# Four of eight V rows on VectorE instead of two, in a diffusion layer with expert lookup

## The diff under test

`BY_PE` goes from 6 to 4: of each eight V rows TensorE takes the first four and VectorE the other four (384 each instead of 576 and 192). VectorE also waits for its own weights, and ahead of a tile's first side row for the fold of the tile before. ScalarE makes 384 diagonal matrices instead of 576.

```diff
-BY_PE = 6
+BY_PE = 4
...
                 self.wait_row(ve, v)
                 buf, k = self.column(v)
                 w, row = self.weight[:, buf, k:k + 1], self.ring[:, v.n % RING, :]
+                ve.wait_ge(self.weight_done, 8 * v.order + v.k // 16 + 1)
                 if v.k == BY_PE:
+                    if v.order:
+                        ve.wait_ge(self.folded, 2 * v.order)
                     o = ve.tensor_scalar(self.side[:], row, w, None, ALU.mult)
```

## The computation

```python
q = (xc @ wq).reshape(PEER_CHUNK, PEER_HEADS, 2, PEER_DQ // 2)
s1 = jnp.einsum('chd,hnd->chn', q[:, :, 0], k1).astype(jnp.float32)
s2 = jnp.einsum('chd,hnd->chn', q[:, :, 1], k2).astype(jnp.float32)
v1, i1 = lax.top_k(s1, PEER_TOPK)
v2, i2 = lax.top_k(s2, PEER_TOPK)
...
sc, pos = lax.top_k(cand, PEER_TOPK)
eidx = jnp.take_along_axis(cidx, pos, axis=-1)
gate = jax.nn.softmax(sc, axis=-1)
act = jax.nn.gelu(jnp.einsum('cd,chkd->chk', xc, u[eidx]).astype(jnp.float32), approximate=False)
return jnp.einsum('chk,chkd->cd', (gate * act).astype(xc.dtype), v[eidx])
```

## Baseline

| | before |
|---|---|
| time, median of 3 runs | 3683.4 us (3682.38 to 3684.04) |
| time of the profiled execution | 3677.49 us |
| its span | 3675.7 us |
| TensorE busy | 2622.4 us (71%) |
| VectorE busy | 2046.3 us (56%) |
| ScalarE busy | 629.9 us (17%) |
| GpSimd busy | 1720.0 us (47%) |
| moved by DMA | 951.74 MB, mean 259 GB/s |
| of that the gathers | 805.40 MB |
| granted TensorE clock | 0.836 |

### Profiler output for the unedited kernel

One profiled execution on the slowest core, in us unless ns is written; L12 is line 12 of the kernel. 1 busy time (PEld: TensorE's weight loads), 2 busy tenths in 40 slices (PEclk: granted clock), 3 DMA queues, 4 the chain that ended last, 5 costly groups with the idle time before them and its releaser, 6 DMA issues. The chain is left out here.

```text
span 3675.7 us, 36460 instructions
## 1 busy us (share of the span) xinstructions
PE 2622.4 (71%) x12787; PEld 1425.7 (39%) x12787; DVE 2046.3 (56%) x4588; ACT 629.9 (17%) x1501; POOL 1720.0 (47%) x1562
## 2 busy tenths in 40 slices
PE   6876875569786987766567786668668855566666
PEld 2623652227443545422134343117447532222222
DVE  1124449956566755898346666111345399756664
ACT  1113111112132211111011211012132111101001
POOL 0000016866544744778567677200000068777775
PEclk8887887879887998888779898879659878888888
DMA  5241148999876977999889899623001289999998
GB/s 182 80 159 34 49 154 301 345 349 359 287 246 225 342 284 270 351 337 344 333 315 374 320 364 365 232 109 124 24 3 49 80 300 342 354 408 407 408 409 337
DMA packets 313339, 951.74 MB, mean 259 GB/s; under 512 B 27694, under 2 KB 86197, under 8 KB 312776
## 3 DMA queue, kind: packets, MB, share of 16 engines
q0 software_dynamic: 221184, 805.40, 59.0%
q1 hardware_dynamic: 90374, 141.34, 11.2%
q10 hardware_dynamic: 1602, 2.67, 0.2%
HBM read 948.16 MB, written 1.05 MB: 258 GB/s over the span
## 5 line engine op out<-in xcount | busy, mean ns | idle before, releaser
L1692 PE MATMUL expert_sum<-expert_rows,diag 128*128 128x512 f32 x2304 | 1236.1, 679 | 494.7 <-DMA expert_rows<-in_peer_v,experts 435.3
L1666 POOL DMA_INDIRECT expert_rows<-in_peer_u,experts x768 | 858.5, 1118 | 891.1 <-DVE experts L1554 439.0
L1666 POOL DMA_INDIRECT expert_rows<-in_peer_v,experts x768 | 851.7, 1109 | 414.0 <-issue 208.7
L1692 PEld LDWEIGHTS expert_sum<-expert_rows,diag 128*128 128x128 f32 x2304 | 462.9, 214 | 1138.7 <-DMA expert_rows<-in_peer_v,experts 634.1
L1742 DVE CUSTOM_DVE_ANT_0 expert_rows<-expert_rows,H 128x1024 f32<-128x1024 f32 x512 | 618.6, 1223 | 236.7 <-DMA expert_rows<-in_peer_u,experts 218.1
L1742 DVE CUSTOM_DVE_ANT_0 expert_rows<-expert_rows,mix 128x1024 f32<-128x1024 f32 x256 | 308.4, 1223 | 111.5 <-DMA expert_rows<-in_peer_u,experts 84.2
L551 PE MATMUL z_ps<-HT,w_in_ring 128*128 128x256 f32 x1184 | 271.1, 390 | 52.0 <-DMA w_in_ring<-in_w_in 52.0
L1759 DVE SCALAR_TENSOR_TENSOR side_sum<-expert_rows,weight,side_sum 128x1024 f32<-128x1024 f32 x186 | 239.4, 1287 | 84.2 <-DMA expert_rows<-in_peer_v,experts 81.3
L551 PEld LDWEIGHTS z_ps<-HT,w_in_ring 128*128 128x128 f32 x1184 | 232.5, 197 | 100.5 <-DMA w_in_ring<-in_w_in 54.4
L1711 ACT ACTIVATE diag<-ident,weight 128x128 f32<-128x128 f32 x576 | 199.2, 391 | 410.8 <-DVE weight L1748 155.9
L379 PE MATMUL mod_ps<-mod_w,cond 128*2 128x512 f32 x256 | 138.0, 701 | 121.2 <-DMA mod_w<-in_mod_w 119.7
(11 more groups left out here) (332 smaller groups left out, 2995.6 us busy)
## 6 DMA issues: line engine op xcount, KB each, us to landing
mod_w<-in_mod_w SPq DMA_DIRECT2D x24, 2048.0 KB, 8.6
w_in_ring<-in_w_in SPq DMA_DIRECT2D x25, 1536.0 KB
S<-in_peer_wq SPq DMA_DIRECT2D x24, 1024.0 KB
w_out<-in_w_out SPq DMA_DIRECT2D x12, 1024.0 KB, 10.3
expert_rows<-in_peer_u,experts POOLq DMA_INDIRECT x768, 6.3
expert_rows<-in_peer_v,experts POOLq DMA_INDIRECT x768, 6.5
dft<-in_k_dft SPq DMA_DIRECT2D x3, 1024.0 KB
cand<-in_peer_k SPq DMA_DIRECT2D x6, 512.0 KB
```

Of the source, the lines that this page charges most:

```text
L1666: po.indirect_dma_start(out=self.ring[:, r.n % RING, :], out_offset=None, in_=g.tables[r.table], in_offset=bass.IndirectOffsetOnAxis(ap=se ...
L1692: mm = pe.matmul(self.acc[:, j, :], self.diag[:, v.rank % DIAGS, :], self.ring[:, v.n % RING, j * BANK:(j + 1) * BANK], start=first, stop= ...
```

## Forecast, written ahead of the run

Transfers were taken to bound the streaming rows, VectorE the Select stages, with TensorE the busier engine in the other mixed stages. 3683 + 43 (Select) - 22 (other mixed) = 3704 us, between 3660 and 3745.

## Measured

Change in run time: +1.2%.

The changed kernel takes 3730.24 us (median of 4 runs, 3716.53 to 3731.72), the kernel before 3682.89 us (4 runs) on the same chip: ratio 1.0121, 95% interval 1.0097 to 1.0145. That is 47 us more. The profiled execution spans 3729.1 us beside 3675.7 us.

A forecast was written before the change was run, and what follows sets the result against it.

The forecast's parts named there:

- Streaming, held to be unchanged: Rows streaming alone, 3300 to 3500 us: transfers bound 2.56 us slots; VectorE goes from 1.57 to 1.89 us, no change.
- Select stages, predicted 43 us longer: Three Select stages, some 550 us: VectorE ends last and gets 45 more rows, 58 us, less 15 absorbed: 43 us longer.
- both terms: Select stages: 58 us of added VectorE work for 45 rows, and perhaps 15 us absorbed by its idle tenth.
- The idle time that absorbs: Select stages: VectorE's idle tenth was to absorb perhaps 15 us of its added 58 us.
- Other mixed stages, predicted 22 us shorter: Mixed stages outside Select, about 150 slots: TensorE busier, 80 us freed against 48 us added on VectorE, 22 us gained.
- The price of a row on TensorE: Whole kernel: each row moved off TensorE frees 2.15 us, so 192 rows shed about 412 us.

The follow-up runs named there:

- load only: Kernel before, TensorE keeping six rows, plus an extra VectorE scratch-tile addition in the slots of the fifth and sixth row: 3734.89 us, ratio 1.0101.
- relief only: TensorE takes four rows of eight as in the change, but VectorE adds only 16 of 1024 columns of the fifth and sixth: 3638.73 us, ratio 0.9865.
- alternating: The change with its four rows of eight per engine taken in turn, even rows TensorE, odd rows VectorE: 3688.53 us, ratio 1.0009 to the kernel before.

## Afterwards

### Why the prediction was right in direction and too small in size

**Main cause.** The change is slower because VectorE's 192 added row additions lie on the path, in the Selects and in the mixed stages alike. Two kernels show it. One gives TensorE four rows of eight as the change does, but lets VectorE add only 16 of 1024 columns of the two moved rows, so that most of them is left out of the sum; it took 3638.7 us. With these two rows added in full, which is the change, it is 3730.2 us (on different chips; the ratios to the kernel before are 0.9865 and 1.0121). The other keeps TensorE's six rows and gives VectorE extra additions of the same size on a scratch tile; it took 3734.9 us beside 3684.8 us before. TensorE's freed time, worth 46 us when nothing replaces it, does not pay for this: simply added up, the 50 us of load and the 46 us of relief would leave 4 us, and the change lost 47 us.

**How the additions reach the time.** GpSimd issues all gathers one after another, so its account can be read as a clock of the rows (whole kernel, each from one profile):

| us | before | after | load only | relief only | alternating |
|---|---|---|---|---|---|
| span | 3675.7 | 3729.1 | 3733.4 | 3638.9 | 3659.5 |
| gathers, in sum | 1710.2 | 1729.5 | 1775.5 | 1703.8 | 1713.4 |
| waits for VectorE to use a row | 256.1 | 292.2 | 250.8 | 243.2 | 259.3 |
| waits for TensorE to use a row | 188.3 | 174.6 | 185.8 | 168.9 | 172.9 |
| waits for the chosen experts | 439.0 | 444.6 | 443.8 | 436.8 | 436.2 |

In the change VectorE uses its rows later (36 us more waiting), and the gathers themselves take 19 us longer. Against the kernel with the relief alone it is 49 and 26 us. The kernel with the extra scratch additions lost its time another way: there the gathers are 65 us longer and the waits for VectorE are not. A second profile of the same work as before (with the change's two waits added) had 1735.4 us of gathers and 253.7 us of waits for VectorE, so 19 us of gathers is within the scatter and 36 us of waits is not. The gathers of U and V rows and the waits for dot products, before, in the change, and the gathers with the scratch additions alone:

```profile
L1666 POOL DMA_INDIRECT expert_rows<-in_peer_u,experts x768 | 858.5, 1118 | 891.1 <-DVE experts L1554 439.0
L1666 POOL DMA_INDIRECT expert_rows<-in_peer_v,experts x768 | 851.7, 1109 | 414.0 <-issue 208.7
...
POOL expert_rows L1666 <- DVE dots L1742: 255.8, 81, 19.3
```

```profile
L1666 POOL DMA_INDIRECT expert_rows<-in_peer_u,experts x768 | 878.3, 1144 | 927.6 <-DVE experts L1554 444.6
L1666 POOL DMA_INDIRECT expert_rows<-in_peer_v,experts x768 | 851.2, 1108 | 414.2 <-issue 225.3
...
POOL expert_rows L1666 <- DVE dots L1742: 291.9, 98, 19.2
```

```profile
L1667 POOL DMA_INDIRECT expert_rows<-in_peer_u,experts x768 | 894.6, 1165 | 891.1 <-DVE experts L1554 443.8
L1667 POOL DMA_INDIRECT expert_rows<-in_peer_v,experts x768 | 880.9, 1147 | 410.2 <-issue 207.6
```

**Streaming, held to be unchanged: borne out by the rate.** Gathers go at 155 in 200 us (156 before) at a DMA share of 1.02, and VectorE is busy 1.88 us of the 2.58 us of a slot. The last part of the kernel differs by 5 us, less than the 17 us by which two profiles of the same work differed there. That the transfers are the bound was only argued. GpSimd has no room there either: its gathers and the 0.30 us between them fill the stretch (first the busy row of the kernel before with its columns PE, PEld, DVE, ACT, POOL, clock, DMA share, GB/s, then GpSimd's waits in it):

```profile
3191.00:3625.00 434.00, 286.25 (x504) 107.76 (x504) 263.96 (x391) 44.14 (x139) 331.33 (x337) 0.83 1.02 406
...
POOL expert_rows L1666 <- issue: 96.3, 316, 0.3
POOL expert_rows L1666 <- PE expert_sum L1692: 6.4, 21, 0.3
```

No run separates the two.

**Select stages, predicted 43 us longer: the direction was right, both terms were too small.** They are 26.1 us longer. The prediction took 180 slots in 550 us, 45 added rows and 58 us of VectorE, less 15 us for its idle time. The three Selects have 272 slots in 810 us. VectorE was busy 68.3 us longer there, for 57 more rows, and 42.2 us of that went into its idle time, which fell from 92.4 to 50.2 us. The idle time that absorbs was the term most mis-sized. The change against the relief alone gives 43.1 us, but that this is the predicted figure is luck. TensorE was taken to give back nothing, and with its relief alone the Selects got 17.0 us shorter (8.3, 4.0 and 4.7). That is not because rows waited for TensorE. The first Select of the kernel before, then of the change (busy row, then GpSimd's waits in it):

```profile
536.00:783.00 247.00, 139.87 (x328) 65.32 (x326) 223.07 (x633) 34.79 (x82) 185.53 (x152) 0.83 0.91 329
...
POOL expert_rows L1666 <- issue: 43.6, 143, 0.3
POOL expert_rows L1666 <- DVE dots L1742: 17.3, 6, 4.7
POOL expert_rows L1666 <- PE expert_sum L1692: 0.9, 3, 0.3
```

```profile
540.00:792.00 252.00, 109.46 (x262) 54.18 (x260) 241.85 (x649) 29.91 (x66) 182.45 (x153) 0.73 0.91 326
...
POOL expert_rows L1666 <- issue: 42.1, 138, 0.3
POOL expert_rows L1666 <- DVE dots L1742: 26.7, 12, 4.7
POOL expert_rows L1666 <- PE expert_sum L1692: 0.9, 3, 0.3
```

In the kernel before, GpSimd is as full as VectorE: gathers and 0.30 us gaps fill 229 of 247 us, waits for TensorE are 0.9 us. The change adds 9.4 us of waits for VectorE's dot products. In the kernel with the relief alone those waits are as before (17.2 us) and the gathers take 177.0 us in place of 185.5, as much as the stage is shorter; why they do, no run says. The timeline of the kernel after in the first Select (start, duration, engine, line, operation, idle before) shows the engines side by side:

```profile
662.97 1.25 POOL L1666 DMA_INDIRECT expert_rows<-in_peer_u,experts  x1 [0.30 <-issue]
...
667.38 1.22 DVE L1742 CUSTOM_DVE_ANT_0 expert_rows<-expert_rows,H 128x1024 f32<-128x1024 f32 x1
667.42 1.99 POOL L1666 DMA_INDIRECT expert_rows<-in_peer_v,experts  x1 [0.31 <-issue]
667.62 5.61 PE L1692 MATMUL expert_sum<-expert_rows,diag 128*128 128x512 f32 x8 [12.19 <-DMA expert_rows<-in_peer_v,experts]
...
668.53 1.28 DVE L1762 SCALAR_TENSOR_TENSOR side_sum<-expert_rows,weight,side_sum 128x1024 f32<-128x1024 f32 x1
669.72 0.94 POOL L1666 DMA_INDIRECT expert_rows<-in_peer_u,experts  x1 [0.30 <-issue]
669.72 1.25 DVE L1742 CUSTOM_DVE_ANT_0 expert_rows<-expert_rows,H 128x1024 f32<-128x1024 f32 x1
```

TensorE was idle for 12.19 us, about four slots of 3 us, the ones whose V rows went to VectorE, while VectorE's dot products, additions and top-k steps stand back to back (it is busy 48.92 of 50 us from 650 to 700). When TensorE's turn came, eight product records took 5.61 us, 0.70 us each, where it took 1.98 us for four, 0.50 us each, in the same stage of the kernel before. The wait is booked to the DMA of the row. GpSimd did not stand still for a buffer meanwhile: from 640 to 678 us each gather starts 0.30 or 0.31 us after the one before has ended, and some take 1.25 to 1.99 us in place of 0.94.

**Other mixed stages, predicted 22 us shorter: the step that failed.** The prediction took TensorE as the busier engine there, set 80 us freed on it against 48 us added on VectorE, and counted 22 us of the difference as gain. They are 24.0 us longer (0.7 us shorter for the latent tokens, 24.7 us longer for the context tokens). First, the sizes were off: the prediction took about 150 slots, and these stages have 326. VectorE was busy 95.9 us longer in them, twice the 48; TensorE was busy 101.3 us less, not 80; its remaining products took longer. So 5 us of difference were there, not 32. The DMA share, taken as 0.67 to 0.83 from 900 to 1470 us, was 0.95 from 1200 to 1300 us. Second, time freed and time added do not count alike. With the relief alone TensorE was busy 119.1 us less and the stages got 18.4 us shorter (24.3 us in the latent stages, and 5.9 us longer in the context ones), 0.15 us for each us freed. With VectorE's two rows added in full on top of that, it was busy 80.9 us more and the stages got 42.4 us longer, 0.52 us for each us added. That 42.4 lies near the predicted 48 is luck, as the 48 stood for half of the rows. In the context stages part is a matter of where rows meet other waits: the modulation stage alone, where TensorE waits for 2 MB loads of weights between its rows, took 114.3 us before, 125.7 us after and 122.7 us with the relief alone. It is the order rather than the number of TensorE's rows: with TensorE's and VectorE's rows in turn it took 116.5 us, and with TensorE's six rows kept but VectorE's two apart 123.3 us. My reading, which no run tests slot by slot: a slot ends with whichever engine is last in it, VectorE in most of the four slots in which it now adds, and a shorter TensorE behind it changes little. Then freed and added time are combined by a maximum in each slot, not by a sum. The Trainium skill (Perfetto Trace Analysis, section "Optimization Strategy") says that the most-contended engine can change over a kernel's regimes; this trace agrees between stages (TensorE busy 130 of 139 us in one, VectorE 45 of 50 us in another). Whether it also changes inside eight slots, as my reading has it, no run here shows.

**The price of a row on TensorE was taken as fixed.** It rose from 2.15 to 2.34 us as the granted clock fell from 0.836 to 0.773, so that TensorE shed 339 us and not 412. The clock is one of two levels, 1.2 and 2.4 GHz, so a lower mean is more time at 1.2 GHz; TensorE had longer gaps ahead of its rows (745.4 us in all beside 494.7). It is not what made the kernel slower: with TensorE's relief alone the clock was 0.782 and the kernel 46 us faster; with extra VectorE additions alone it was 0.835 and the kernel 50 us slower.

**Not the added waits:** alone they gave 3682.0 us beside 3684.8 us.

**What stays open.** The same four rows on each engine, but taken in turn, took 3688.5 us (ratio 1.0009, 0.9975 to 1.0042), so in that order nearly the whole loss is gone, most of it in the mixed stages and the latent mixer of layer 1. A run of four VectorE rows as such is not shown to be the reason: with TensorE's six rows kept, extra scratch additions cost 57 us in every other slot and 50 us in four slots in a row. What is left is how TensorE's own rows stand, alone or together with VectorE's; no run moves TensorE's rows alone. The chunked RWKV stage of the latent tokens, in which the two orders differ by 14 to 15 us, in the kernel before, in the change, and alternating (the stretch and its length; busy us and count of PE, PEld, DVE, ACT, POOL; clock, DMA share, GB/s):

```profile
1176.00:1315.00 139.00, 129.97 (x1758) 82.26 (x1756) 97.85 (x210) 32.34 (x79) 96.11 (x88) 0.99 0.91 325
```

```profile
1188.00:1328.00 140.00, 115.07 (x1709) 80.65 (x1708) 111.86 (x224) 29.03 (x68) 95.76 (x88) 0.89 0.89 323
```

```profile
1174.00:1299.00 125.00, 107.37 (x1709) 74.20 (x1708) 110.89 (x222) 28.61 (x66) 95.34 (x84) 0.98 0.94 344
```

The change has the same 1709 product records as the alternating order but is busy with them 7.7 us longer, with the clock at 0.89 and not 0.98, and the stage is 15 us longer. GpSimd waited 31.9 us for VectorE's dot products in it (12 times), and 18.1 us (3 times) in the alternating order. So the difference shows at two places, TensorE's products at a lower clock and rows that VectorE uses late; which one brings the other, or whether both come from four slots in a row without a TensorE row, no run separates. The clock does not differ everywhere: in the second Select both orders have 0.78.

### What to carry to other kernels

When two in-order engines share a fixed sequence of slots, an offload is not priced by "time freed here minus time added there". Count the slots of each stage from the order itself rather than from the look of the slices, and measure the two prices apart. A run with the work taken away and not replaced gives what freed time is worth (46 us of time for 342 us less TensorE work here), and the step from there to the full change gives the price of the added work. A load made up on a scratch tile is a weaker test: here the gathers took 65 us longer with it, in the real change 19 us. Look also at the engine that issues the transfers: it can be full in a stage although its share of the whole span is 47%. If the split is to be even, try taking turns row by row before blocks: here that was worth 42 us by the medians (3730.2 and 3688.5 us, on different chips; 1.1% by the ratios).

### What the runs showed of the hardware that was not expected

A gather issued by GpSimd takes 0.94 us in most cases, but 1.8 to 2.0 us in some that start beside a long VectorE operation, as the timeline above shows (1.99 us at 667.42 beside the dot product at 667.38). Over the kernel before, 805 of 1536 gathers start inside a VectorE operation of more than 0.9 us and take 1.25 us in the mean; the others take 0.96 us. After the change 955 do (1.22 us; the others 0.97 us). The Trainium skill (SBUF — State Buffer, section "SBUF: two separate sides") tells of a port pair that VectorE and GpSimd hold in turn, and says that GpSimd can't write the descriptors of a DMA from its own queue while VectorE runs an operation in a 2-port mode; an operation with two inputs from SBUF takes the pair, by that section, only against a GpSimd operation that reads SBUF. The trace agrees with a delay, 1.25 us beside 0.96 us, next to VectorE operations with two float32 inputs from SBUF; that it is this port pair no run isolates. GpSimd is busy 47% of the span, but where it is full the delay counts. In the first Select and in the last part of the kernel before, gathers and the gaps between them fill 229 of 247 us and 428 of 434 us.
